# A two-layer latent diffusion block: exponentials ahead of a group's copy and square, key rotaries at later chunks, one pair of expert places in quarters

## The chip, the cores and the metric

The kernel runs on one core of a Trainium2 chip. The metric is the device time of one execution in microseconds, taken as the median of several runs. The profiled execution is one more run of the same program with the hardware profiler on; its engines are TensorE (PE, with its weight loads as PEld), VectorE (DVE), ScalarE (ACT), GpSimd (POOL) and the DMA issuing queue of SyncE (SP).

## What is computed

Two layers over 256 latent tokens and 256 context tokens of width 1024 (the second layer computes only keys and values of the context). In each layer a modulated RMSNorm, one input projection, four mixers side by side (pooling, differential attention, a gating MLP, neighbourhood attention), a gated merge with an output projection, and then a mixture of 16 experts with expert-choice routing. Cut to what the change touches:

```python
dk, dv, nk, nv, dq, nq, pz, su, sv, gz = split_cols(hx @ w_in, COL_SIZES)
k_all = concatenate([dk_c, rope2d(dk, tabs)])          # keys: rotary on the latent half
# differential attention: 4 heads, two maps each, 128 queries at a time
s = einsum('bqhmd,bkhmd->bhmqk', q, k) * DIFF_DH ** -0.5
p = softmax(s); a = p[:, :, 0] - lam * p[:, :, 1]
o = rmsnorm(einsum('bhqk,bkhe->bqhe', a, v), g) * (1.0 - lam_init)
# neighbourhood attention: 8 heads, a bias of the window, softmax over latent and context keys
# experts: y = (silu(x @ w1) * (x @ w3)) @ w2 for the 32 tokens that each of 16 experts picks
```

## The kernel before

**Stages.** For each layer the program runs the input projection in 36 chunks of weights, then 32 merge units, then the output projection, the routing and the experts. Every weight of the projections is split into a high and a low fp32r part: ScalarE copies the high one (`high`, line 1810), VectorE subtracts for the low one (`low`, line 2293), and TensorE runs three products for it. Weights come through a ring of six slots that SP fills in a fixed order; a slot is free when the subtraction (or accumulation) that read it is done. All engines run lists that were written out by hand, in program order, with semaphores between them.

**Projections.** `GROUPS` gives the order su, sv, pz, dk, dv, nk, nv, dq, nq, four chunks each. Groups of form "t" (sv, dv, nv) keep several PSUM tiles open over four chunks, which are copied out after the last one, alternately by VectorE and ScalarE; the next group's chunks take the same four PSUM banks in turn and wait until the copy of each is done. The rotary of two heads of keys or queries is four VectorE steps (lines 2527 to 2530): a shuffle, two products, a sum. In layer 1 `KEY_TURNS` (line 48) says after which chunks the two key rotaries are queued; `w_units` puts each one behind the chunk that follows. In the same stage VectorE also accumulates modulation rows for later (`accumulate`, lines 2312 and 2314), up to two of 1024 columns for each chunk.

**Attention in the merge.** The first 16 merge units carry the attention between their gate and projection matmuls (`unit_events`). A layer has blocks of one query tile and one head (two maps or two heads of 64): first differential, then neighbourhood, four to a group; 32 blocks in layer 0, 16 in layer 1. Step i holds, on TensorE, the scores of block i (line 1371, after the exponentials of block i-1), the values of block i-2, the transposes of the probabilities of block i-1 (`turn`, line 1393). On VectorE it holds the maxima of block i (line 2621, with the window's bias at line 2619 before it in a neighbourhood block) and, ahead of the next step, the normalised probabilities of block i (`probabilities`). On ScalarE it holds the exponentials of block i (line 1989) and the copies of the turned probabilities (line 2006). All values of a group gather in PSUM bank 4. In step 4g+5, when group g is complete, ScalarE copies a differential group to SBUF and squares it in PSUM (lines 1970 and 1971), or copies a neighbourhood group out (line 1975); VectorE then sums the squares (line 2634, in program order right behind the maxima of that step), GpSimd takes the root, VectorE scales the group (line 2581) in step 4g+6, and TensorE turns it in step 4g+7 (line 1426). The values of the next group wait for the sum.

**Experts.** Weights of the experts come in blocks of 2 MB into places of SBUF (nine in layer 0, ten in layer 1); the order of the blocks is fixed, w1, w3 and w2 of two (layer 0) or four (layer 1) experts at a time. The first fill of all places is issued during the mixers. `FIRST_PIECES` (line 36) says in how many pieces each place is released by TensorE after its first use and filled for the second time (`pieces_freed`, `second_loads`, lines 680 and 1010). SP issues pairs of places in order, waiting for each release. For one place of each layer (`AHEAD`) the first half of the first block lies in another buffer, so that only the second half remains to be filled in `second_loads`.

Of the kernel before, what the change touches and what calls it, by code (L numbers as in the profile page):

```python
# [9 lines left out]
T = 256  # L10
# [22 lines left out]
AHEAD = ((5, 3), (9, 3))  # L33
OUTPUT_LOADS = ({0: ((4, 0), (5, 0)), 2: ((4, 1), (5, 1)), 4: ((4, 2), (5, 2))}, {2: ((4, 0), (4, 2))})
OUTPUT_REST = (((4, 3), (5, 3)), ((4, 1), (4, 3)))
FIRST_PIECES = (4, 4, 4, 4, 2, 2, 2, 2, 2, 2)

# [5 lines left out]
HALF_SWAP = [i ^ 16 for i in range(32)]  # L45
TURN_BANKS = (2, 3, 7)
OPEN, OPEN_BANKS, OPEN_MODS = 4, (0, 4, 1, 5), (6, 3)
KEY_TURNS = (("dv", 1), ("nk", 0))
POOL_AFTER = (("dq", 2), ("dq", 3), ("nq", 0), ("nq", 1))
NW = 4 * len(GROUPS)  # L50
NC_ALL = NW + NBR * KD + KD
# [80 lines left out]
def w_units(l):  # L132
# [5 lines left out]
    for i, (name, kind, col) in enumerate(GROUPS):  # L138
        wide = name in KV or streams(l) == 2
        tiles = 4 if wide else 2  # L140
        for ch in range(4):
# [20 lines left out]
            if name == "dq" and ch % 2 or name == "dk" and ch % 2 and l == 0:  # L162
                later.append(dict(kind="rope", name=name, pair=ch // 2, by="dve"))
            if l and (name, ch) in KEY_TURNS:
                later.append(dict(kind="rope", name="dk", pair=KEY_TURNS.index((name, ch)), by="dve"))
            if (name, ch) in POOL_AFTER:
# [128 lines left out]
def build(nc, A, out):  # L295
    f32, f32r = mybir.dt.float32, mybir.dt.float32r
    ACT = mybir.ActivationFunctionType
# [5 lines left out]
    with ctx:  # L303
# [3 lines left out]
        def signal(name, *per_layer):  # L307
            return Signal(ctx.enter_context(nc.semaphore(name)), list(per_layer))
# [44 lines left out]
        PS = ctx.enter_context(nc.psum_tensor("PS", [128, 8, 512], f32))  # L353
# [9 lines left out]
        def unit_of(i, n=1):  # L363
            return arena[:, i:i + n, :].rearrange("p a b -> p (a b)")

        region = {nm: unit_of(i).rearrange("p (a b) -> p a b", a=4)
                  for nm, i in (("pz", 0), ("dq", 1), ("su", 2), ("nq", 3), ("sv", 3), ("dk", 4), ("nk", 5),
                                ("dv", 6), ("nv", 7))}
# [91 lines left out]
        on = work[:, 6, :]  # L460
# [109 lines left out]
        tr_made = signal("tr_made", *[len(u) for u, _ in TU])  # L570
        at_act = signal("at_act", *[n["act"] for _, n in TU])
        at_dve = signal("at_dve", *[n["dve"] for _, n in TU])
        pv = signal("pv", *NB)
        NG = [n // 4 for n in NB]
        o_square = signal("o_square", *[n // 2 for n in NG])
# [3 lines left out]
        o_norm = signal("o_norm", *NG)  # L579
# [79 lines left out]
        def place_at(l, q):  # L659

            P = ESLOT + EXTRA[l]
            if q < ROUNDS[l] * P:
                return q % P, q // P
            q -= ROUNDS[l] * P
            return q % ESLOT, ROUNDS[l] + q // ESLOT

        def uses(l, p):

            return sum(place_at(l, q)[0] == p for q in range(6 * E))
# [10 lines left out]
        def pieces_freed(p, u):  # L680


            return FIRST_PIECES[p] if u == 0 else 1

        def loads_upto(l, p, u):
# [4 lines left out]
            if p in AHEAD[l]:  # L690
                in_pieces.append(p)
                n += 1 if u == 0 else -(FIRST_PIECES[p] // 2) + 1
            return (PIECES if p in in_pieces else 1) + n
# [12 lines left out]
        def freed_before(l, p):  # L706


            return sum(uses(m, p) + FIRST_PIECES[p] - 1 for m in range(l) if uses(m, p))

# [128 lines left out]
        def _(sync):  # L839
# [78 lines left out]
            for l in range(L):  # L918
# [9 lines left out]
                def freed(i, n, at_):  # L928


                    p, u = place_at(l, 6 * G * at_ + n)
                    return place_freed[p], (i - at_) * G + freed_before(l, p) + FIRST_PIECES[p] - 1 + u

# [76 lines left out]
                def second_loads(p0, p1):  # L1010


                    for c in range(FIRST_PIECES[p0]):
                        for p in range(p0, p1):
                            if p in AHEAD[l] and c < FIRST_PIECES[p] // 2:
                                continue
# [768 lines left out]
        def _(act):  # L1785
# [116 lines left out]
            for l in range(L):  # L1902
# [17 lines left out]
                for u in units:  # L1920
# [8 lines left out]
                    if u["kind"] == "pool":  # L1929
                        g = u["g"]  # L1930
# [4 lines left out]
                    if u["kind"] == "tile":  # L1935
                        act.wait_ge(*(chunk_sum.at(l, u["q"] + 1) if u["last"] else tile_sum.at(l, u["sums"])))
                        o, w = region[u["name"]][:, u["m"], :], 512
                    else:
                        act.wait_ge(*chunk_sum.at(l, u["q"] + 1))
                        w = u["tokens"]  # L1940
                        o = region[u["name"]][:, u["ch"], 0:w]
# [10 lines left out]
                blocks, nb = BL[l], NB[l]  # L1952
                tr, tr_n = TU[l]

                def attention(i_):

                    for u in tr:
                        if u["slot"] == i_ and u["kind"] == "o":
                            _, s, qt, _ = blocks[4 * u["g"]]
                            act.wait_ge(*tr_made.at(l, u["t"] + 1))  # L1960
                            act.wait_ge(*lam_step.at(l, 2))
                            nc.scalar.activation(region["dq"][:, :, s * T + qt * 128:s * T + (qt + 1) * 128],
                                                 PS[:, TURN_BANKS[u["t"] % 3], :].rearrange("p (a b) -> p a b", a=4),
                                                 ACT.Copy, scale=subg).then_inc(at_act.sem, 1)
                    g = (i_ - 5) // 4
                    if (i_ - 5) % 4 == 0 and 0 <= g < NG[l] and blocks[4 * g][0] == "diff":
                        act.wait_ge(*pv.at(l, 4 * g + 4))
                        if g >= 1:
                            act.wait_ge(*tr_made.at(l, [u["t"] for u in tr if u["kind"] == "o" and u["g"] == g - 1][0] + 1))
                        nc.scalar.activation(on, PS[:, 4, :], ACT.Copy)  # L1970
                        nc.scalar.activation(PS[:, 4, :], PS[:, 4, :], ACT.Square).then_inc(o_square.sem, 1)
                    elif (i_ - 5) % 4 == 0 and 0 <= g < NG[l]:
                        _, s, qt, _ = blocks[4 * g]
                        act.wait_ge(*pv.at(l, 4 * g + 4))
                        nc.scalar.activation(region["nq"][:, :, s * T + qt * 128:s * T + (qt + 1) * 128],
                                             PS[:, 4, :].rearrange("p (a b) -> p a b", a=4)[:, :, ::-1], ACT.Copy)\
                            .then_inc(o_norm.sem, 1)
                    copies_first = i_ - 1 < nb and i_ >= 1 and blocks[i_ - 1][0] == "na"
                    if copies_first:
                        turned_copies(i_)  # L1980
                    if i_ < nb:
                        kind, s, qt, h = blocks[i_]
                        nk = 2 * T if s == 0 else T
                        act.wait_ge(*maxes.at(l, i_ + 1))
                        if i_ >= 2:
                            t_last = max(u["t"] for u in tr if u["kind"] == "p" and u["b"] == i_ - 2)
                            act.wait_ge(*tr_made.at(l, t_last + 1))
                        for a in range(2):
                            ins = nc.scalar.activation(p_t[:, i_ % 2, a, 0:nk], PS[:, a, 0:nk], ACT.Exp,  # L1989
                                                       bias=nmx[:, i_ % 2, a:a + 1],  # L1990
                                                       accum_out=rs[:, i_ % 2, a:a + 1])
                        ins.then_inc(exps.sem, 1)
                    if not copies_first:
                        turned_copies(i_)

                def turned_copies(i_):

                    for u in tr:
                        if u["slot"] == i_ and u["by"] == "act" and u["kind"] == "p":
                            b = u["b"]  # L2000
                            nkt = 4 if blocks[b][1] == 0 else 2
                            act.wait_ge(*tr_made.at(l, u["t"] + 1))
                            readers = [v["b"] for v in tr[:u["t"]] if v["kind"] == "p" and v["t"] % 2 == u["t"] % 2]
                            if readers:
                                act.wait_ge(*pv.at(l, readers[-1] + 1))
                            nc.scalar.activation(at[:, u["t"] % 2, 0:nkt * 128], PS[:, TURN_BANKS[u["t"] % 3], 0:nkt * 128],
                                                 ACT.Copy).then_inc(at_act.sem, 1)
# [976 lines left out]
```

## Time and profile before

| | us |
|---|---|
| median of 3 runs | 1947.17 |
| lowest and highest | 1943.72, 1947.39 |
| the profiled execution | 1947.62 |
| its span, first to last instruction | 1945.8 |
| TensorE busy in the span | 1826.7 (94%) |
| VectorE, ScalarE, GpSimd busy | 822.9, 454.2, 121.1 |

Layer 0's mixers run to about 637 us, its experts to about 1100, layer 1's mixers to about 1487 and its experts to the end. Matmuls are pipelined, so a busy TensorE isn't TensorE at its peak; what matters for this change is where it stands still and for whom, which the timeline gives in square brackets ahead of an instruction.

### The profile page before, as it was taken

To read this page: it belongs to the slowest core of one execution; us is meant where nothing else is said; L and a number is where in the kernel's file an instruction comes from. 1 tells how busy PE (TensorE), PEld (TensorE's weight loads), DVE (VectorE), ACT (ScalarE), POOL (GpSimd) and SP (SyncE) were. 2 spreads that over 40 slices of the span, in tenths; PEclk is the share of its full clock that TensorE was granted. 3 is DMA by queue.
4 is the path that set the end of the run, shared out by engine and by line. 5 is a ranking of instruction groups with operands and counts; after the bars stand their busy time and mean duration, and the time that the engine had idled before them with its cause. 6 is when DMAs were issued, how large, how long until landed. Compare 5 with 4: busy or idle time off the path is not lost. (4 is left out here: it accounts for less than half of the span.)

```text
span 1945.8 us, 26825 instructions
## 1 busy us (share of the span) xinstructions
PE 1826.7 (94%) x11180; PEld 1090.5 (56%) x11180; DVE 822.9 (42%) x1250; ACT 454.2 (23%) x802; POOL 121.1 (6%) x137
## 2 busy tenths in 40 slices
PE   8999999999999999999989999999999998878786
PEld 5888766678888433333323587877997332222222
DVE  3766655756854322222212467668775010101001
ACT  4222244443222300000000332355443000000001
POOL 2080000000001000000000043000000000000000
PEclk9999999999999999999999999999999999999999
DMA  9635321114748999999999766643598999999997
GB/s 351 228 97 184 124 71 55 59 56 140 250 178 313 373 392 428 426 428 427 429 428 424 276 206 226 211 158 110 207 339 309 404 428 428 428 427 429 427 428 302
DMA packets 92993, 564.60 MB, mean 290 GB/s; under 512 B 10124, under 2 KB 10264, under 8 KB 68952
## 3 DMA queue, kind: packets, MB, share of 16 engines
q1 hardware_dynamic: 91832, 556.60, 72.9%
q0 software_dynamic: 512, 4.40, 0.6%
q10 hardware_dynamic: 544, 2.10, 0.3%
q8 instruction: 79, 1.29, 0.3%
q14 instruction: 26, 0.21, 0.0%
HBM read 561.99 MB, written 1.06 MB: 289 GB/s over the span
## 5 line engine op out<-in xcount | busy, mean ns | idle before, releaser
L1100 PE MATMUL PS<-hTr,wr 128*128 128x512 f32 (+1 forms) x2688 | 517.2, 348 | 5.5 <-DVE arena L2558 2.1
L1100 PEld LDWEIGHTS PS<-hTr,wr 128*128 128x128 f32 x2688 | 427.1, 190 | 73.2 <-issue 10.1
L1686 PE MATMUL PS<-arena 128*32 128x512 f32 x1560 | 286.6, 605 | 44.1 <-DMA e_wr<-in_moe_w 21.8
L2293 DVE TENSOR_TENSOR wr<-ring_par,wr 128x1024 fp32r<-128x1024 f32 x148 | 187.2, 1265 | 136.6 <-ACT wr L1810 136.0
L1810 ACT ACTIVATE wr<-ring_par 128x1024 fp32r<-128x1024 f32 x148 | 156.4, 1057 | 271.7 <-PE PS L1100 267.3
L1686 PEld LDWEIGHTS PS<-arena 128*32 128x32 f32 x1560 | 79.8, 111 | 236.1 <-issue 220.3
L1100 PE MATMUL PS<-wr,hTr 128*128 128x512 f32 x816 | 188.5, 391 | 0.0
L2841 DVE TENSOR_TENSOR x_work<-x_work,PS 128x512 f32<-128x512 f32 x72 | 45.8, 684 | 330.6 <-PE PS L1100 330.6
L1100 PEld LDWEIGHTS PS<-wr,hTr 128*128 128x128 f32 x816 | 151.8, 188 | 33.3 <-issue 0.9
L1686 PE MATMUL PS<-e_h,arena 128*32 128x512 f32 x720 | 124.8, 608 | 14.9 <-DMA e_h<-in_moe_w 14.7
L1686 PE MATMUL PS<-e_wr,arena 128*32 128x512 f32 x392 | 124.5, 609 | 0.4 <-PE PS L1686 0.4
L1686 PE MATMUL PS<-arena,nab 128*32 128x512 f32 x480 | 110.9, 597 | 9.2 <-DMA e_wr<-in_moe_w 6.1
L2119 ACT ACTIVATE arena<-PS 128x512 f32<-128x512 f32 x24 | 13.0, 595 | 408.9 <-PE PS L1686 408.8
L2869 DVE TENSOR_TENSOR nab<-PS,arena 128x512 f32<-128x512 f32 x24 | 15.5, 686 | 210.3 <-PE PS L1686 210.3
L1686 PE MATMUL PS<-e_h,nab 128*32 128x512 f32 x608 | 92.5, 593 | 6.5 <-DMA e_h<-in_moe_w 5.9
L1686 PEld LDWEIGHTS PS<-e_h,arena 128*32 128x32 f32 x720 | 36.3, 112 | 89.0 <-issue 89.0
L2314 DVE SCALAR_TENSOR_TENSOR spare<-ring_par,cond,spare 128x1024 f32<-128x1024 f32 x63 | 80.9, 1311 | 1.3
L2681 DVE SCALAR_TENSOR_TENSOR x_work<-x_work,PS 128x512 f32<-128x512 f32 (+1 forms) x56 | 32.1, 573 | 106.4 <-PE PS L1100 106.3
L2049 ACT ACTIVATE x_work<-PS 128x512 f32<-128x512 f32 (+1 forms) x64 | 31.5, 491 | 176.3 <-PE PS L1100 176.3
L1686 PE MATMUL PS<-e_wr,nab 128*32 128x512 f32 x256 | 72.5, 601 | 0.0
L1989 ACT ACTIVATE x_work<-PS,small 128x512 f32<-128x512 f32 (+1 forms) x96 | 58.2, 614 | 61.1 <-DVE small L2621 60.7
L1686 PEld LDWEIGHTS PS<-arena,nab 128*32 128x32 f32 x480 | 29.4, 110 | 75.4 <-issue 73.5
(250 smaller groups left out, 1947.1 us busy)
## 6 DMA issues: line engine op xcount, KB each, us to landing
arena<-in_moe_w SPq DMA_DIRECT2D x71, 2048.0 KB, 17.3
e_h<-in_moe_w SPq DMA_DIRECT2D x42, 2048.0 KB, 19.1
ring_par<-in_w_in SPq DMA_DIRECT2D x136, 512.0 KB, 4.2
ring_par<-in_w_mod SPq DMA_DIRECT2D x94, 512.0 KB, 4.6
e_wr<-in_moe_w SPq DMA_DIRECT2D x22, 2048.0 KB, 20.5
arena<-in_moe_w SPq DMA_DIRECT2D x36, 512.0 KB, 6.4
ring_par<-in_w_br SPq DMA_DIRECT2D x64, 256.0 KB, 3.5
e_h<-in_moe_w SPq DMA_DIRECT2D x32, 512.0 KB, 12.8
```

The source lines that it names most:

```text
L1100: return nc.tensor.matmul(o, a, b, start=first, stop=last)
L1686: ins = nc.tensor.matmul(PS[r:r + CAP, bank + h, :], src[:, k, r:r + CAP], rows_in(l, 6 * G * at_ + n + g, p, kk)[:, h * 512:(h + 1) * 512 ...
L1810: nc.scalar.activation(wr[:, j % 2, 0, :], ring[:, slot, :], ACT.Copy).then_inc(w_hi.sem, 1)
L1989: ins = nc.scalar.activation(p_t[:, i_ % 2, a, 0:nk], PS[:, a, 0:nk], ACT.Exp, bias=nmx[:, i_ % 2, a:a + 1], accum_out=rs[:, i_ % 2, a:a + 1])
L2049: nc.scalar.activation(sgt[:, n % 2, 0:tok], PS[:, 5, 0:tok], ACT.Tanh, scale=0.5)\
L2119: nc.scalar.activation(sil[:, h * 512:(h + 1) * 512], PS[:, h, :], ACT.Silu)\
L2293: nc.vector.tensor_tensor(wr[:, j % 2, 1, :], ring[:, slot, :], wr[:, j % 2, 0, :].bitcast(f32), ALU.subtract).then_inc(w_lo.sem, 1)
L2314: i = nc.vector.scalar_tensor_tensor(out=o, in0=ring[:, slot, :], scalar=c, in1=o, op0=ALU.mult, op1=ALU.add)
L2681: nc.vector.scalar_tensor_tensor(out=dst, in0=sgt[:, n % 2, 0:tok], scalar=1.0, in1=PS[:, 6, 0:tok], op0=ALU.add, op1=ALU.mult)\
L2841: nc.vector.tensor_tensor(xs_, xs_, PS[:, comb_bank(l, j, h) + s, :], ALU.add)\
L2869: nc.vector.tensor_tensor(ysb[:, h * 512:(h + 1) * 512], PS[:, 4 + h, :], g2r[:, h * 512:(h + 1) * 512], ALU.mult).then_inc(y_ready.sem, 1)
```

## The change

Three edits. On ScalarE the whole branch that copies and squares (or copies out) the finished group moves from ahead of the turned copies and exponentials of its step to behind the exponentials; where the turned copies come after the exponentials, the branch stands between the two. In layer 1 the two key rotaries are queued after the first two neighbourhood value chunks in place of the second value chunk and the first neighbourhood key chunk, so they run after chunks nv 1 and nv 2 and no longer after dv 2 and nk 1. Places 8 and 9 of the experts are released and refilled after their first use in four pieces in place of two.

```diff
-FIRST_PIECES = (4, 4, 4, 4, 2, 2, 2, 2, 2, 2)
+FIRST_PIECES = (4, 4, 4, 4, 2, 2, 2, 2, 4, 4)
-KEY_TURNS = (("dv", 1), ("nk", 0))
+KEY_TURNS = (("nv", 0), ("nv", 1))
@@ ScalarE, attention(i_)
-                    g = (i_ - 5) // 4
-                    if (i_ - 5) % 4 == 0 and 0 <= g < NG[l] and blocks[4 * g][0] == "diff":
-                        act.wait_ge(*pv.at(l, 4 * g + 4))
-                        if g >= 1:
-                            act.wait_ge(*tr_made.at(l, [u["t"] for u in tr if u["kind"] == "o" and u["g"] == g - 1][0] + 1))
-                        nc.scalar.activation(on, PS[:, 4, :], ACT.Copy)
-                        nc.scalar.activation(PS[:, 4, :], PS[:, 4, :], ACT.Square).then_inc(o_square.sem, 1)
-                    elif (i_ - 5) % 4 == 0 and 0 <= g < NG[l]:
...
                     copies_first = i_ - 1 < nb and i_ >= 1 and blocks[i_ - 1][0] == "na"
                     if copies_first:
                         turned_copies(i_)
                     if i_ < nb:
...
                             ins = nc.scalar.activation(p_t[:, i_ % 2, a, 0:nk], PS[:, a, 0:nk], ACT.Exp,
...
                         ins.then_inc(exps.sem, 1)
+                    g = (i_ - 5) // 4
+                    if (i_ - 5) % 4 == 0 and 0 <= g < NG[l] and blocks[4 * g][0] == "diff":
...
+                    elif (i_ - 5) % 4 == 0 and 0 <= g < NG[l]:
...
                     if not copies_first:
                         turned_copies(i_)
```

## Rows read from the trace of the kernel before

**Rows 1.** Stages: us, busy us (instructions) by engine, granted clock, DMA share, GB/s.

```profile
300.00:420.00 120.00, 119.01 (x672) 82.86 (x671) 77.31 (x146) 54.34 (x137) 4.51 (x3) 1.00 0.19 62
700.00:1050.00 350.00, 327.10 (x2724) 109.02 (x2716) 76.07 (x136) 22.39 (x35) 0.00 (x0) 0.99 1.00 425
1280.00:1390.00 110.00, 107.62 (x830) 90.05 (x829) 80.89 (x135) 57.45 (x124) 3.06 (x2) 1.00 0.36 128
```

**Rows 2.** Timeline, layer 1's last value chunk: start, us, engine, line, operation, [idle before <-releaser].

```profile
1191.09 0.73 DVE L2527 STREAM_SHUFFLE x_work<-arena 128x512 f32<-128x512 f32 x1
...
1194.04 1.29 DVE L2558 COPY arena<-PS 128x512 f32<-128x512 f32 x2
...
1194.79 12.79 PE L1100 MATMUL PS<-hTr,wr 128*128 128x512 f32 x48 [2.06 <-DVE arena L2558]
```

**Rows 3.** Windows of 2 us after it: TensorE busy, granted clock, DMA share, GB/s.

```profile
1194.00:1196.00 2.00, 1.21 (x4) 0.84 0.93 379
1196.00:1198.00 2.00, 2.00 (x6) 0.50 0.34 57
1198.00:1200.00 2.00, 2.00 (x9) 0.81 0.88 303
```

**Rows 4.** Timeline, layer 1's last neighbourhood value chunks.

```profile
1233.05 2.66 DVE L2314 SCALAR_TENSOR_TENSOR spare<-ring_par,cond,spare 128x1024 f32<-128x1024 f32 x2
...
1237.87 1.23 DVE L2293 TENSOR_TENSOR wr<-ring_par,wr 128x1024 fp32r<-128x1024 f32 x1 [2.16 <-ACT wr L1810]
...
1241.96 5.91 PE L1100 MATMUL PS<-hTr,wr 128*128 128x256 f32 x48
```

**Rows 5.** Timeline, layer 1, attention step 5.

```profile
1304.20 1.22 DVE L2621 TENSOR_REDUCE small<-PS 128x2 f32<-128x1024 f32 x1 [0.57 <-PE PS L1100]
...
1305.28 0.60 ACT L1970 ACTIVATE x_work<-PS 128x512 f32<-128x512 f32 x1 [2.55 <-PE PS L1100]
...
1305.77 0.59 ACT L1971 ACTIVATE PS<-PS 128x512 f32<-128x512 f32 x1
...
1306.40 0.69 DVE L2634 TENSOR_REDUCE small<-PS 128x4 f32<-128x512 f32 x1 [0.97 <-ACT PS L1971]
...
1306.94 0.69 ACT L1989 ACTIVATE x_work<-PS,small 128x512 f32<-128x512 f32 x1
...
1307.77 1.13 PE L1100 MATMUL PS<-arena 64*128 64x512 f32 x4 [0.67 <-ACT x_work L1989]
...
1310.05 0.66 PE L1393 MATMUL PS<-cst,x_work 128*128 128x128 f32 x4
```

**Rows 6.** Timeline, layer 0, attention step 13.

```profile
324.20 0.69 DVE L2621 TENSOR_REDUCE small<-PS 128x2 f32<-128x512 f32 x1 [0.23 <-DVE x_work L2681]
...
324.97 0.59 ACT L1971 ACTIVATE PS<-PS 128x512 f32<-128x512 f32 x1
...
325.93 0.47 ACT L1989 ACTIVATE x_work<-PS,small 128x256 f32<-128x256 f32 x1
...
328.85 0.44 PE L1393 MATMUL PS<-cst,x_work 128*128 128x128 f32 x2 [0.15 <-DVE x_work L2598]
```

**Rows 7.** Timeline, layer 0, attention steps 17 to 19.

```profile
347.06 1.23 DVE L2621 TENSOR_REDUCE small<-PS 128x2 f32<-128x1024 f32 x1
...
348.32 0.62 ACT L1971 ACTIVATE PS<-PS 128x512 f32<-128x512 f32 x1
...
357.60 0.66 PE L1426 MATMUL PS<-cst,x_work 128*128 128x128 f32 x4 [0.83 <-DVE x_work L2581]
```

**Rows 8.** Timeline, layer 1, attention steps 9 to 11.

```profile
1329.88 0.68 DVE L2634 TENSOR_REDUCE small<-PS 128x4 f32<-128x512 f32 x1
...
1339.61 0.60 PE L1426 MATMUL PS<-cst,x_work 128*128 128x128 f32 x4
```

**Rows 9.** Windows in the experts, columns as in rows 3.

```profile
705.00:710.00 5.00, 4.64 (x48) 1.00 1.00 336
1520.00:1525.00 5.00, 5.00 (x28) 1.00 1.03 419
```

More of the change, by code:

```diff
@@ L1964, in attention @@
                                                  ACT.Copy, scale=subg).then_inc(at_act.sem, 1)
-                    g = (i_ - 5) // 4
-                    if (i_ - 5) % 4 == 0 and 0 <= g < NG[l] and blocks[4 * g][0] == "diff":
-                        act.wait_ge(*pv.at(l, 4 * g + 4))
-                        if g >= 1:
-                            act.wait_ge(*tr_made.at(l, [u["t"] for u in tr if u["kind"] == "o" and u["g"] == g - 1][0] + 1))
-                        nc.scalar.activation(on, PS[:, 4, :], ACT.Copy)
-                        nc.scalar.activation(PS[:, 4, :], PS[:, 4, :], ACT.Square).then_inc(o_square.sem, 1)
-                    elif (i_ - 5) % 4 == 0 and 0 <= g < NG[l]:
[L1973 to L1977, printed above, removed]
                     copies_first = i_ - 1 < nb and i_ >= 1 and blocks[i_ - 1][0] == "na"
@@ L1992, in attention @@
                         ins.then_inc(exps.sem, 1)
+                    g = (i_ - 5) // 4
+                    if (i_ - 5) % 4 == 0 and 0 <= g < NG[l] and blocks[4 * g][0] == "diff":
+                        act.wait_ge(*pv.at(l, 4 * g + 4))
+                        if g >= 1:
+                            act.wait_ge(*tr_made.at(l, [u["t"] for u in tr if u["kind"] == "o" and u["g"] == g - 1][0] + 1))
+                        nc.scalar.activation(on, PS[:, 4, :], ACT.Copy)
+                        nc.scalar.activation(PS[:, 4, :], PS[:, 4, :], ACT.Square).then_inc(o_square.sem, 1)
+                    elif (i_ - 5) % 4 == 0 and 0 <= g < NG[l]:
+                        _, s, qt, _ = blocks[4 * g]
+                        act.wait_ge(*pv.at(l, 4 * g + 4))
+                        nc.scalar.activation(region["nq"][:, :, s * T + qt * 128:s * T + (qt + 1) * 128],
+                                             PS[:, 4, :].rearrange("p (a b) -> p a b", a=4)[:, :, ::-1], ACT.Copy)\
+                            .then_inc(o_norm.sem, 1)
                     if not copies_first:
```

## The prediction

> **What bounds the kernel now.** I read the busy time by stages first: in layer 0's attention and merge TensorE works 119 of 120 us, in layer 1's 107.6 of 110, and over layer 0's experts the DMA queues move 425 GB/s without a break [rows 1]. So up to the experts TensorE's own instruction stream sets the time, and in the experts the stream of weights does. The second view, the timeline of layer 1's projections, has the one wait of TensorE that is long there: 2.06 us at 1194.79, ended by a VectorE copy of a value tile that had stood behind a key rotary [rows 2]. The third, granted clock in stretches of 2 us, shows what follows it: 0.84, 0.50 and 0.81, so part of it at 1.2 GHz [rows 3]. The fourth, the timeline around each copy and square of a finished group, shows how close VectorE's softmax work is to TensorE's next transposes [rows 5 to 8]. A delay of TensorE ahead of the experts should reach the end whole: each expert place is reloaded when TensorE frees it, and in layer 0 the stream still has holes at 705 to 710 (336 GB/s) that end with such a release [rows 9].
>
> **Part A, the exponentials ahead.** In step 4g+5 of the attention ScalarE copied group g (0.5), squared it (0.6) and then took that step's exponentials. Nothing is added or removed; the square now ends later, by the time of the exponentials. On VectorE the sum of that square (line 2634) stands, in program order, ahead of the next weight subtraction and of the same step's normalised probabilities, which TensorE transposes next. So VectorE's wait moves, and with it the probabilities. All six such steps of the differential groups (four in layer 0, two in layer 1), by their rows:
>
> Layer 1, step 5 [rows 5]. The maxima end at 1304.20 + 1.22 = 1305.42. New: two exponentials, 2 x 0.69 = 1.38, then copy and square, 1305.28 to 1305.77 + 0.59 = 1.08; square done at 1307.88 against 1306.36, 1.52 later. What follows on VectorE up to the probabilities was back to back, and TensorE's transposes began at 1310.05 as soon as they were there. So they begin 1.52 later. The score matmuls ahead of them no longer wait 0.67 for the exponentials, but TensorE then waits behind them: the 0.67 is not a gain on top. Cost 1.52.
>
> Layer 0, step 13 [rows 6]. Maxima end at 324.89; exponentials of 256 keys 2 x 0.47 = 0.94; copy and square 1.08; done at 326.91 against 324.97 + 0.59 = 325.56. The transposes at 328.85 already waited 0.15 for the probabilities. Cost 1.35.
>
> Layer 0, step 17 [rows 7]. Maxima end at 348.29, so the square ends at 348.29 + 1.38 + 1.08 = 350.75 against 348.94, 1.81 later. VectorE is behind there all through the next step, and TensorE waits 0.83 at 357.60 for the normalised group, the end of that backlog. Between 0.8 (VectorE has some short waits that give time back) and 1.81; I take 1.4.
>
> Layer 1, step 9 [rows 8]. The block here has a neighbourhood bias, so its maxima are late as at step 17, and the sum starts later by about as much, 1.8; but VectorE waits for ScalarE several times before TensorE asks for the group at 1339.61, without a wait now. Between 0 and 1.8; I take 0.5, nearer the lower end.
>
> Layer 0, steps 5 and 9: the eight projection matmuls, or twelve of the gates, lie between and VectorE is idle after; 0, or 1.35 each if that cover is too thin. The four steps that copy a neighbourhood group have no sum behind them, and their exponentials waited for the maxima anyway: 0. The order of the turned probabilities' copies behind the square stays, and ends at the same time. Sum of A: 1.52 + 1.35 + 1.4 + 0.5 = +4.8; from -0.7 (only the score wait of rows 5 counts) to +9.3 (all in full).
>
> **Part B, the key rotaries.** A rotary is four steps on VectorE, 1191.09 to 1194.04, 2.95 us [rows 2]. Without it the value tile's copy starts at 1191.09 and TensorE finds its bank free: the 2.06 goes, and with it the slow clock, 2 x (0.16 + 0.50 + 0.19) = 1.70 us of full clock [rows 3]. Next late there would be the weight subtraction for the next chunk, which has been done before. The second rotary's old place had no wait of TensorE behind it. In their new places both lie ahead of the last value tiles: after the accumulations, 1233.05 + 2.66 = 1235.71, come rotary 2.95, subtraction 1.23, rotary 2.95, copy 0.65 (half of rows 2's pair), which ends at 1243.5, while TensorE began the next group at 1241.96 [rows 4]. The next group's first bank is that of this copy, so a new wait of about 1.55 us stands there; both sides move earlier alike, since ScalarE's and VectorE's work there follows TensorE's chunks. The ring's DMA issues move with the subtractions and are not late. The wait is shorter than the one that went with a clock drop, so I give it none. Sum of B: -2.06 - 1.70 + 1.55 = -2.2; between -3.8 (no new wait) and +1.0 (clock not regained, and the new wait as long as a whole rotary).
>
> **Part C, quarters.** Places 8 and 9 are released and reloaded in 512 KB quarters: in layer 0 place 8 alone, in layer 1 both (of place 9 only its second half). Its first piece can go out about half a piece's time earlier. In layer 0 that fills a hole in the stream, but the hole at 705 to 710 follows, which ends when TensorE frees the next place; what is moved earlier is idle there [rows 9]. In layer 1 the stream is full by then. Two more issues on SP per layer, behind nothing. Cost 0 to 0.5, or a gain up to 1.2 (one 512 KB transfer at 425 GB/s) if that hole closes too; I take +0.1: while pieces are in flight the stream moves 419 GB/s [rows 9] against 425 [rows 1], over 3 MB 0.1 us. The Trainium skill (DMA: Bandwidth & Descriptors, Measured) asks for 1 MiB or more in a DMA for three quarters of the peak rate. By that rule 512 KB pieces would run at under 330 GB/s, an estimate from that page, and 3 MB would lose over 2 us; the row with several pieces in flight does not agree, and I go by the row.
>
> **Sum.** +4.8 - 2.2 + 0.1 = +2.7 us. On the profiled execution (1947.62; its span 1945.8 and 1.8 around it) that makes 1950.3; it lies 0.45 above the median of the runs, so the forecast is 1947.2 + 2.7 = 1949.9, 0.14% more.
>
> **Rivals.**
> (1) Slower by the clock: the new waits of TensorE, 1.55 at the query chunks and some 1.7 to 2.2 at layer 1's step 5 (the old 0.67 and the new 1.52), are near the 2.06 that a drop followed. From a wait of that length on, each costs 1.7 more: 1949.9 + 1.7 = 1951.6, with two 1953.3. For it: rows 3. Against: the waits of 0.67 and 0.83 have full clock [rows 1, 5, 7]; nothing between is seen in these stages.
> (2) VectorE isn't what TensorE waits for (its sum is covered): A gives the 0.67 back, B its 2.2: 1947.2 - 2.8 = 1944.4. Against: rows 5 and 6, where the transposes start as the probabilities end.
> (3) Layer 0's 2.75 is swallowed by the expert stream: 1949.9 - 2.75 = 1947.2. It needs the first reloads not to hang on TensorE; rows 9 speak against it.
> (4) A as in (2) and B with no new wait: 1947.2 - 0.7 - 3.8 = 1942.7. Against it also rows 4.
>
> **How the numbers follow.** Chances: forecast 0.50 (own range 1947.5 to 1951.5), (1) 0.20, (2) 0.10, (3) 0.10, (4) 0.10. What can be told from no change here is about 0.2%, 3.9 us. (4) is faster: 0.10. (1) and the upper 0.12 of the forecast are slower: 0.32. The rest is 0.58. The range leaves out (4) and the upper tail of (1): 1944.0 to 1953.5.
>
> **What would show it.** Of A: the sum at line 2634 starts 1.3 to 1.9 later after its scores; waits of TensorE for VectorE of over 1 us at the transposes of layer 0's step 14 and layer 1's step 6; the wait at turning out the last group of layer 0 grows from 0.83 to over 1.5; no wait of 0.67 at layer 1's score. Of B: no wait and full clock at the first neighbourhood key chunk, one of 1 to 2 us at the first query chunk. Of C: the expert stream of both layers as before from its last hole on. I am wrong if TensorE's idle time in both attention stages doesn't rise by 3 us or more, if the new wait at the query chunks is missing, or if layer 0's experts start later and end at the same time.

## The result, and the profile after

| | us |
|---|---|
| changed kernel, median of 20 runs | 1950.41 (1947.87 to 1955.10) |
| kernel before, median of 20 runs | 1946.07 (1943.72 to 1948.67) |
| ratio, 95% interval | 1.0022 [1.0015, 1.0028] |
| the profiled execution of the changed kernel | 1948.44 (its span 1946.6) |

The change makes the kernel 4.3 us slower, with an interval of 2.9 to 5.5 us. The forecast was +2.7, at 1949.9, in a range of 1944.0 to 1953.5. The two profiled executions lie only 0.8 us apart, so the difference has to be looked for by stages. Five instructions mark them: the first turn of probabilities in layer 0 (line 1393), the first instruction of its experts (1606), the first of layer 1's projections (1200), and the same two lines in layer 1. Timeline of TensorE, kernel before:

```profile
252.87 0.66 PE L1393 MATMUL PS<-cst,x_work 128*128 128x128 f32 x4
...
649.34 2.80 PE L1606 MATMUL PS<-x_work,selp 128*64 128x512 f32 x12
...
1103.34 1.04 PE L1200 MATMUL PS<-cst,x_work 128*128 128x128 f32 x8
1280.02 0.66 PE L1393 MATMUL PS<-cst,x_work 128*128 128x128 f32 x4
...
1501.47 2.81 PE L1606 MATMUL PS<-x_work,selp 128*128 128x512 f32 x6
```

The same, changed kernel:

```profile
252.85 0.66 PE L1393 MATMUL PS<-cst,x_work 128*128 128x128 f32 x4
...
652.04 2.37 PE L1606 MATMUL PS<-x_work,selp 128*64 128x512 f32 x10
...
1104.43 1.04 PE L1200 MATMUL PS<-cst,x_work 128*128 128x128 f32 x8
1278.99 0.66 PE L1393 MATMUL PS<-cst,x_work 128*128 128x128 f32 x4
...
1502.69 2.81 PE L1606 MATMUL PS<-x_work,selp 128*128 128x512 f32 x6
```

From mark to mark: layer 0's attention and merge 649.34 - 252.87 = 396.5 before and 399.2 after (+2.7), its experts 454.0 and 452.4 (-1.6), layer 1's projections 176.7 and 174.6 (-2.1), its attention and merge 221.4 and 223.7 (+2.3). The -1.6 of the experts is not the change's, as the repeats below show.

**Part A, layer 0.** Timeline of the changed kernel at step 13 and from step 17 on, to set beside [rows 6] and [rows 7]; square brackets give the idle time ahead of an instruction and what ended it. The exponentials are line 1976 now, copy and square 1985 and 1986:

```profile
324.18 0.69 DVE L2621 TENSOR_REDUCE small<-PS 128x2 f32<-128x512 f32 x1 [0.23 <-DVE x_work L2681]
...
326.30 0.60 ACT L1986 ACTIVATE PS<-PS 128x512 f32<-128x512 f32 x1
...
326.93 0.69 DVE L2634 TENSOR_REDUCE small<-PS 128x4 f32<-128x512 f32 x1 [2.06 <-ACT PS L1986]
...
329.64 0.48 DVE L2598 SCALAR_TENSOR_TENSOR x_work<-x_work,small 128x256 f32<-128x256 f32 x1
...
330.18 0.44 PE L1393 MATMUL PS<-cst,x_work 128*128 128x128 f32 x2 [1.50 <-DVE x_work L2598]
...
352.13 0.69 DVE L2634 TENSOR_REDUCE small<-PS 128x4 f32<-128x512 f32 x1 [1.91 <-ACT PS L1986]
...
354.67 1.09 PE L1393 MATMUL PS<-cst,x_work 128*128 128x128 f32 x8 [0.41 <-DVE x_work L2605]
...
360.31 0.65 PE L1426 MATMUL PS<-cst,x_work 128*128 128x128 f32 x4 [1.80 <-DVE x_work L2581]
```

VectorE stands still for 2.06 and 1.91 us at the sum, with the subtraction and the probabilities behind it, and TensorE pays for it three times.

**Part A, layer 1.** Steps 5 and 10 to 11, beside [rows 5] and [rows 8]:

```profile
1303.16 1.22 DVE L2621 TENSOR_REDUCE small<-PS 128x2 f32<-128x1024 f32 x1 [0.57 <-PE PS L1100]
...
1306.88 0.69 DVE L2634 TENSOR_REDUCE small<-PS 128x4 f32<-128x512 f32 x1 [2.49 <-ACT PS L1986]
...
1307.62 1.16 PE L1100 MATMUL PS<-arena,x_work 128*128 128x128 f32 x8 [0.49 <-DVE small L2634]
...
1310.53 0.66 PE L1393 MATMUL PS<-cst,x_work 128*128 128x128 f32 x4 [1.75 <-DVE x_work L2598]
...
1340.64 0.66 PE L1426 MATMUL PS<-cst,x_work 128*128 128x128 f32 x4 [0.31 <-DVE x_work L2581]
```

The wait of 0.67 for the exponentials [rows 5] is gone, and 0.49 for the sum and 1.75 for the probabilities stand in its place.

**Part B.** The first neighbourhood key chunk, its clock in windows of 2 us (columns as in [rows 3], with the weight loads and the other engines between), and the first query chunk:

```profile
1192.17 1.28 DVE L2558 COPY arena<-PS 128x512 f32<-128x512 f32 x2
...
1193.74 2.60 PE L1100 MATMUL PS<-hTr,wr 128*128 128x512 f32 x10
```

```profile
1195.00:1197.00 2.00, 2.00 (x10) 1.64 (x9) 1.90 (x3) 0.00 (x0) 0.00 (x0) 1.00 0.97 356
```

```profile
1239.34 0.69 DVE L2530 TENSOR_TENSOR arena<-arena,x_work 128x512 f32<-128x512 f32 x1
1240.07 1.29 DVE L2558 COPY arena<-PS 128x512 f32<-128x512 f32 x2
...
1240.81 2.41 PE L1100 MATMUL PS<-hTr,wr 128*128 128x256 f32 x18 [1.31 <-DVE arena L2558]
```

No bracket at 1193.74, where 2.06 stood before [rows 2], and full clock behind it (1.00, that is 2.4 GHz; 0.50 is 1.2 GHz, called half clock below). At the query chunks TensorE now waits 1.31 us for the copy of the value tile that stands behind the second rotary.

**Part C.** Layer 0's stream around the reload of place 8, the kernel before:

```profile
695.00:700.00 5.00, 5.00 (x52) 1.48 (x48) 0.00 (x0) 0.00 (x0) 0.00 (x0) 1.00 0.78 249
700.00:705.00 5.00, 5.00 (x52) 1.51 (x48) 0.00 (x0) 0.00 (x0) 0.00 (x0) 1.00 0.96 372
```

The changed kernel:

```profile
695.00:700.00 5.00, 5.00 (x52) 1.49 (x48) 1.71 (x3) 1.26 (x1) 0.00 (x0) 1.00 0.94 354
700.00:705.00 5.00, 5.00 (x52) 1.56 (x48) 0.00 (x0) 0.00 (x0) 0.00 (x0) 1.00 0.89 302
705.00:710.00 5.00, 4.64 (x44) 1.28 (x40) 1.49 (x4) 0.00 (x0) 0.00 (x0) 1.00 1.03 410
```

The low window is 695 to 700 before (249 GB/s) and 700 to 705 after (302), with layer 0 running 2.7 us later, so this pair doesn't show what the quarters do by themselves; c_only below does. The 336 of [rows 9] at 705 to 710 is no mark of the kernel before: in its repeats the same window has 397 and 377. Over the experts the stream stays at 425 GB/s, as in [rows 1].

### The profile page after: what moved, and what is told of

It is laid out like the page before. It is cut to its first block and busy times, and to the rows that moved or that the text cites. A ratio compares the mean times of both kernels' runs of the same rounds, so it can differ in the third digit from the quotient of the medians.

```text
span 1946.6 us, 26830 instructions
## 1 busy us (share of the span) xinstructions
PE 1826.8 (94%) x11180; PEld 1090.3 (56%) x11180; DVE 823.3 (42%) x1250; ACT 453.9 (23%) x802; POOL 121.3 (6%) x137
## 5 line engine op out<-in xcount | busy, mean ns | idle before, releaser
L1100 PEld LDWEIGHTS PS<-hTr,wr 128*128 128x128 f32 x2688 | 425.9, 189 | 72.3 <-issue 10.1
L2049 ACT ACTIVATE x_work<-PS 128x512 f32<-128x512 f32 (+1 forms) x64 | 31.5, 492 | 175.0 <-PE PS L1100 175.0
```

The lines of the kernel that those rows point to most:

```text
L1100: return nc.tensor.matmul(o, a, b, start=first, stop=last)
L2049: nc.scalar.activation(sgt[:, n % 2, 0:tok], PS[:, 5, 0:tok], ACT.Tanh, scale=0.5)\
```

## The experiments

The theory at this point: A costs 5 us, because VectorE's in-order wait for the square moves behind the exponentials; B gains 2.1 in an execution that has the slow clock behind the old wait; C does nothing. Each part alone comes first, then A by layers and with VectorE's sum moved, then B at other chunks, then repeats. All are edits of the kernel before. The table gives the ratio of their runs to those of the kernel before on the same chip, and in the profiled execution the three stages, from mark to mark as above.

| kernel | median, us (runs) | ratio, interval | layer 0 attention, merge | layer 1 projections | layer 1 attention, merge |
|---|---|---|---|---|---|
| before | 1946.07 (20) | | 396.5 | 176.7 | 221.4 |
| changed | 1950.41 (20) | 1.0022 [1.0015, 1.0028] | 399.2 | 174.6 | 223.7 |
| a_only | 1954.07 (5) | 1.0039 [1.0025, 1.0052] | 399.2 | 176.7 | 223.7 |
| a_only_2 | 1952.70 (7) | 1.0037 [1.0025, 1.0048] | 400.8 | 176.7 | 223.9 |
| b_only | 1944.56 (11) | 0.9992 [0.9983, 1.0001] | 396.5 | 174.6 | 221.5 |
| c_only | 1947.08 (11) | 1.0006 [0.9997, 1.0015] | 396.5 | 175.0 | 221.4 |
| a_sum_later | 1948.52 (11) | 1.0015 [1.0006, 1.0024] | 395.9 | 175.1 | 222.8 |
| a_layer0 | 1949.76 (11) | 1.0017 [1.0008, 1.0026] | 399.2 | 176.7 | 222.2 |
| a_layer1 | 1948.60 (11) | 1.0009 [1.0000, 1.0018] | 396.5 | 175.1 | 223.7 |
| b_early | 1943.62 (11) | 0.9985 [0.9976, 0.9994] | 396.5 | 173.0 | 221.4 |
| best | 1943.67 (11) | 0.9983 [0.9974, 0.9992] | 395.9 | 173.0 | 221.8 |
| before_2, before_3 | one run each | | 396.5, 396.5 | 176.7, 175.1 | 221.4, 221.4 |
| after_2 | one run | | 399.2 | 174.5 | 223.7 |

**The exponentials ahead, alone (a_only).** The change with both constants as before:

```diff
 FIRST_PIECES = (4, 4, 4, 4, 2, 2, 2, 2, 2, 2)
 KEY_TURNS = (("dv", 1), ("nk", 0))
```

> Only the exponentials ahead of the group's copy and square. The theory of VectorE's order (the sum of the square at line 2634 stands ahead of the next probabilities) expects 4.8 us more than before, ratio 1.002 to 1.003, with new waits of TensorE for VectorE of about 1.5 us at layer 0's step 14, 0.4 and 0.9 at steps 18 and 19, and 1.5 to 1.8 at layer 1's step 6, and with the 2.06 us wait at layer 1's first neighbourhood key chunk still there. If the loss is made by the rotaries or the quarters, this kernel is within 1 us of before; if layer 0's part is swallowed by the expert stream, it is 2 us slower.

Both attention stages are as long as with the whole change, so A alone lengthens them, by 2.7 and 2.3 us. The runs stood 8 us above the kernel before, 3 more than the stages say (interval 4.9 to 10.1 us, which just holds the 5.0); for that it was run again below.

**The rotaries alone (b_only).**

```diff
-KEY_TURNS = (("dv", 1), ("nk", 0))
+KEY_TURNS = (("nv", 0), ("nv", 1))
```

> Only the key rotaries at the later value chunks. Expected: the wait of 2.06 us at the first neighbourhood key chunk is gone, a new one of 1.3 us stands at the first query chunk: 0.75 us less than before where no slow clock followed the old wait, 2.4 us less where one did, so a ratio of 0.9987 to 0.9997. If the rotaries cost more in their new place than in the old one, it is 1 us slower.

The stage takes 174.6 us and the median is 1.5 us lower, with an interval that just reaches 1. That is less than the 2.1 of the two profiled executions. The other kernels show why: those with the old rotary places take 176.7 us in some executions and 175.1 in others.

**The quarters alone (c_only).**

```diff
-FIRST_PIECES = (4, 4, 4, 4, 2, 2, 2, 2, 2, 2)
+FIRST_PIECES = (4, 4, 4, 4, 2, 2, 2, 2, 4, 4)
```

> Only places 8 and 9 in quarters. Expected within 0.5 us of before. The theory that layer 0's stream gains by the earlier pieces expects the waits of TensorE for weights in layer 0's experts (from 870 us on) to come about 1 us later with respect to TensorE's start of the experts than they do now and the whole 1 us less; the rule of large transfers expects 1 to 2 us more.

```profile
695.00:700.00 5.00, 5.00 (x52) 1.56 (x48) 0.58 (x1) 0.10 (x1) 0.00 (x0) 1.00 0.94 327
700.00:705.00 5.00, 5.00 (x52) 1.51 (x48) 0.00 (x0) 0.00 (x0) 0.00 (x0) 1.00 0.92 318
```

SP issues the four pieces of place 8 from 695.26 to 700.4, each as TensorE frees it, and a piece lands about 5 us after its issue. So the reload begins to fill the first of the two windows (327 GB/s in place of 249) and leaves less for the second (318 in place of 372); over both the mean is 322 against 310 before, and 315 and 319 in before's repeats. Layer 0's experts take 454.6 us, as against 452.2 to 454.0 in the three profiles of before, so the gain of 1 us does not show, and the median is 1.0 us higher with an interval from -0.6 to 2.9, which tells no loss either. The Trainium skill (DMA: Bandwidth & Descriptors, Measured) wants 1 MiB or more for three quarters of the peak rate; with several pieces of 512 KB in flight at the start of layer 1's experts the stream of before moves 419 GB/s [rows 9], so the rows here show no such loss.

**VectorE's sum behind the next probabilities (a_sum_later).** As a_only, with the sum taken out of the step:

```diff
                         if after[0] == "att":
                             probabilities(after[1])
+                            group_sum(after[1] - 1)
```

> As a_only, but on VectorE the sum of the square (and the mean behind it) stands behind the next probabilities in place of ahead of them. If VectorE's order is what makes the loss, TensorE's new waits shrink to a few tenths (layer 0 step 14: 0.3, step 18: 0, layer 1 step 6: values wait to about 0.3 later than before) and the kernel is within 1 us of before, 4 us under a_only. If ScalarE's order by itself makes it (turned copies, gates or weight copies that come later), it is as slow as a_only.

TensorE's waits over 0.4 us in both attention stages that the kernel before doesn't have so:

```profile
357.11 0.66 PE L1426 MATMUL PS<-cst,x_work 128*128 128x128 f32 x4 [0.72 <-DVE x_work L2581]
...
1306.03 1.16 PE L1100 MATMUL PS<-arena,x_work 128*128 128x128 f32 x8 [1.09 <-DVE small L2636]
...
1331.16 1.09 PE L1417 MATMUL PS<-x_work,arena 128*64 128x128 f32 x16 [0.83 <-DVE small L2636]
```

In layer 0 the order that cost 2.7 us now gains 0.6 (395.9). So it is not the exponentials on ScalarE that cost there, but the place of VectorE's wait, ahead of the probabilities. In layer 1 the cost shrinks from 2.3 to 1.4 but stays: there the next thing TensorE asks for is the values of the next group, which need the sum themselves. By the waits it is 1.09 - 0.67 + 0.83 = 1.25; the rest is half clock just ahead of the last mark, told below. The median was expected within 1 us of the kernel before and is 2.4 us above it, interval 1.2 to 4.7, while the stages add to 0.8. The profiled execution is the fastest of the eleven runs (1946.09), so its stages can't show what the others lose; what makes the rest stays open.

**One layer at a time (a_layer0, a_layer1).** The branch becomes a function, called at one place or the other:

```diff
+                    if not (l == 0):
+                        group_copied(i_)
                     copies_first = i_ - 1 < nb and i_ >= 1 and blocks[i_ - 1][0] == "na"
...
                         ins.then_inc(exps.sem, 1)
+                    if l == 0:
+                        group_copied(i_)
```

> The exponentials stand ahead of the group's copy and square in layer 0 alone; layer 1, the key rotaries and the expert pieces are as in the kernel before. Theory: the attention and merge of layer 0 take 2.7 us longer (first turn of probabilities to first expert matmul 399.2 us in place of 396.5, as in the kernel that has the order in both layers), with TensorE waiting 1.5 us for VectorE at the transposes of step 14 and 1.8 us for the scaled last group; layer 1 shows no wait over 1.3 us at its transposes (step 6), and its stage stays at 221.4. All of it reaches the end: ratio about 1.0014. Rival, the expert stream swallows it: the same waits, but the time is within 0.5 us of the kernel before, and the second half of layer 0's experts is shorter by 2 us or more.

> The exponentials stand ahead of the group's copy and square in layer 1 alone. Theory: layer 0 is as before (its wait for the scaled last group 0.8 us, no wait of 1.5 us at step 14), layer 1's attention and merge take 2.3 us longer (223.7 us in place of 221.4), with waits of TensorE of 1.75 us at the transposes of step 6 and 0.5 us at the values of its first neighbourhood blocks; ratio about 1.0012. Rival, the layers' costs add to more than their sum by stages (the kernel with the order in both layers was 8 us longer in its few runs, its stages together 5.0): then this one and the one with layer 0 alone stand together 7 us or more above the kernel before.

Each layer has its own waits and none of the other's. Layer 1's stage in a_layer0 (222.2) is 0.7 longer by a single gap of TensorE, 0.73 us at 1425.29, for which the profile names no engine. Layer 0 alone costs 3.2 us in the medians (2.7 by its stage), layer 1 alone 2.0 (2.3). In the profiled execution of a_layer0 the experts take no less than before (1107.07 - 653.02 = 454.1 us, as against 454.0), so the delay of layer 0 reaches the end and is not swallowed by the stream.

**The rotaries at the key chunks (b_early).** Earlier than in the change: behind the second and third neighbourhood key chunks, where no value tile is to be copied:

```diff
-KEY_TURNS = (("dv", 1), ("nk", 0))
+KEY_TURNS = (("nk", 0), ("nk", 1))
```

> Only the key rotaries are moved, both by less than in the change: they run after the neighbourhood key chunks nk 1 and nk 2, not after dv 2 and nk 1. Theory: the wait of 2.06 us at the first neighbourhood key chunk goes, and with it the half clock that followed it in some executions; the first query chunk has no wait of 1.3 us, since no rotary stands ahead of the neighbourhood value tiles' copies. The stage from the first projection chunk of layer 1 to the first turn of probabilities takes 173.0 us (176.7 with a slow clock, 175.1 without; 174.55 where the rotaries stand at the value chunks); ratio 0.998 to 0.999. Rival, the second rotary delays VectorE's subtraction for the next chunk: a wait of TensorE of 1 us or more at a neighbourhood key or value chunk, and a stage of 174 us or more.

```profile
1193.10 4.19 PE L1100 MATMUL PS<-hTr,wr 128*128 128x512 f32 x17
...
1237.54 0.69 DVE L2558 COPY arena<-PS 128x512 f32<-128x512 f32 x1 [1.10 <-PE PS L1100]
1238.70 2.56 PE L1100 MATMUL PS<-hTr,wr 128*128 128x256 f32 x20
```

Neither the first neighbourhood key chunk nor the first query chunk has a wait, and VectorE is the one that waits at 1237.54. The stage takes 173.0 us, 1.6 less than with the change's places, and the median is 3.0 us below the kernel before. So the change took away the right wait and paid for it at the next value tiles without need.

**Layer 0's order with the later sum, and the earlier rotaries (best).** Layer 0 as in a_sum_later, layer 1 as before, KEY_TURNS as in b_early:

> Layer 0 has the exponentials ahead of the group's copy and square and the sum of the squares on VectorE behind the next normalised probabilities; layer 1 has the old order; the key rotaries run after nk 1 and nk 2. Theory: layer 0's attention and merge 395.9 us (0.6 less than before), layer 1's projection to the first turn 173.0 us (2.1 less, or 3.7 less than an execution with the slow clock), layer 1's attention and merge 221.4 as before; together 2.6 to 4.3 us less, ratio 0.9978 to 0.9987. Rival, the gains are given back behind the mixers: the same stages, but a time within 1 us of the kernel before, with the expert stages longer by as much.

The stages came as expected (395.9, 173.0, 221.8, of which 0.4 is half clock just ahead of the last mark, told below), and the ratio is the lowest of all, 0.9983. Its median is that of b_early, though: the 0.6 us of layer 0 are too little for these runs to show. Both are faster than the two kernels compared here.

**Repeats (before_2, before_3, a_only_2, after_2).** Nothing edited:

> The kernel before, unchanged, profiled once more, to see whether the half clock behind the wait of 2.06 us at the first neighbourhood key chunk belongs to the kernel or to the execution. If it belongs to the kernel: 1.2 GHz again some 1.4 us behind the wait, and 176.7 us from layer 1's first projection chunk to its first turn of probabilities. If to the execution: as likely full clock and 175.1 us, all else the same.

> A second repeat of the kernel before, unchanged. If the half clock behind the 2.06 us wait belongs to the kernel, it is there in both repeats (176.7 us from layer 1's first projection chunk to its first turn); if to the execution, with about even chances in each (176.7 or 175.1 us).

```profile
1197.00:1199.00 2.00, 2.00 (x6) 1.55 (x5) 1.85 (x2) 0.00 (x0) 0.00 (x0) 0.50 0.84 199
```

```profile
1195.00:1197.00 2.00, 2.00 (x11) 1.65 (x10) 1.90 (x3) 0.00 (x0) 0.00 (x0) 1.00 0.38 59
```

The first line is from before_2, the second from before_3, beginning 2.3 and 1.4 us behind the start of the same matmuls (1194.70 and 1193.58): 1.2 GHz in one, 2.4 in the other, 176.7 and 175.1 us for the stage. Over the nine profiled executions that have the old wait of 2.06 us, half clock followed it in five (before, before_2, a_only, a_only_2, a_layer0). It belongs to the execution, not to the kernel, and costs 176.69 - 175.07 = 1.62 us where it comes.

> The kernel with the exponentials ahead in both layers and nothing else changed, timed again, since its first five runs stood 8 us above the kernel before, while its stages are 5.0 us longer and the two kernels with the order in one layer each add up to 5.2. If the stages tell all: ratio 1.0025 to 1.0030, the rest of the first time being the spread of the opening and of the experts' stages. Rival, the two delays together cost more than each alone: ratio 1.0035 or more again, and a stage of this profile that is longer than in both kernels with one layer by 1 us or more.

The ratio was 1.0037, after 1.0039 the first time: the rival's number. And layer 0's stage is 1.6 us longer than in any other kernel with this order. The reason for the longer stage is in the clock behind the 1.80 us wait for the scaled group. Timeline, then windows of 2 us:

```profile
360.15 0.66 PE L1426 MATMUL PS<-cst,x_work 128*128 128x128 f32 x4 [1.80 <-DVE x_work L2581]
```

```profile
360.00:362.00 2.00, 1.85 (x8) 0.72 (x8) 1.15 (x4) 1.07 (x3) 0.00 (x0) 0.84 0.04 15
362.00:364.00 2.00, 2.00 (x18) 1.57 (x16) 1.66 (x2) 0.00 (x0) 0.00 (x0) 0.50 0.00 0
```

So one of A's new waits can itself be followed by half clock; no wait in this profile is longer than in the kernels with one layer, so nothing shows that the two delays multiply.

Half clock also came at a place that lies mostly behind the last mark, where layer 1's routing passes to the experts. The kernel before, then a_only, then a_only in a window of 2 us:

```profile
1499.14 0.29 PE L1585 MATMUL PS<-cst,arena 16*128 16x16 f32 x2 [0.89 <-DVE arena L2777]
...
1501.47 2.81 PE L1606 MATMUL PS<-x_work,selp 128*128 128x512 f32 x6
```

```profile
1505.71 0.29 PE L1585 MATMUL PS<-cst,arena 16*128 16x16 f32 x2 [0.90 <-DVE arena L2777]
...
1508.04 4.40 PE L1606 MATMUL PS<-x_work,selp 128*128 128x512 f32 x6
```

```profile
1508.00:1510.00 2.00, 2.00 (x4) 0.96 (x4) 0.00 (x0) 0.00 (x0) 0.00 (x0) 0.50 0.05 20
```

The same six matmuls take 4.40 us in a_only, 4.17 in a_only_2, 4.16 in a_sum_later and 3.92 in best, and 2.81 in the other ten profiled executions, though the wait of 0.89 or 0.90 us ahead of them stands in all fourteen. From that mark to the end of the span these four take 444.7 to 445.8 us and the ten others 443.4 to 444.8. So a_only's profiled execution, 8.0 us longer than that of before, has 5.0 in its two attention stages, 1.4 behind the last mark, 1.3 ahead of the first, where no edit reaches, and 0.3 in layer 0's experts.

> The changed kernel, unchanged, profiled once more, to see whether its new waits of TensorE (1.5 and 1.8 us in layer 0's attention, 1.3 us at the first query chunk, 1.75 us in layer 1's attention) are ever followed by half clock, as the 1.80 us wait was in one execution of the kernel with the exponentials ahead alone. If they are: layer 0's attention and merge 400.8 us in place of 399.2, or layer 1's 225.3 in place of 223.7. If that was something else: 399.2 and 223.7 and full clock, with 174.6 from layer 1's first projection chunk to its first turn either way.

After_2 has the same waits (1.50, 1.80, 1.31, 1.75) with full clock behind all of them. From the start of layer 0's experts to layer 1's first projections it takes 455.1 us and before_3 452.2, the other way round than in the first pair of profiles: the -1.6 there was spread. Of the five profiled executions with the 1.80 us wait one had the half clock, of the five with the 1.75 us wait in layer 1 none. How far half clock fills the gap between a_only's 7 to 8 us and the 5.0 of its stages stays open; both intervals (from 4.9 us) just hold the 5.0.

## Why the prediction was right, and where it was off

**Bound.** The changed kernel's windows in layer 0's merge and, shifted by the 1.03 us that layer 1's attention begins earlier, in layer 1's, beside [rows 1]:

```profile
300.00:420.00 120.00, 116.28 (x660) 80.62 (x659) 75.96 (x143) 53.20 (x133) 4.46 (x3) 1.00 0.19 60
1278.97:1388.97 110.00, 105.60 (x813) 87.88 (x812) 79.55 (x134) 56.50 (x122) 3.16 (x2) 1.00 0.37 126
```

TensorE is busy for 116.3 us in place of 119.0, and for 105.6 in place of 107.6: its idle time grows by 2.7 and 2.0 us, which is the stages' loss but for 0.2. Together 4.75 us, where the prediction had asked for 3 or more. As predicted, a delay ahead of the experts reaches the end: a_layer0, with 2.7 us more in layer 0 alone, is 3.2 us slower.

**Part A, layer 1, step 5.** Predicted 1.52, with the 0.67 not a gain on top. Measured 0.49 + 1.75 - 0.67 = 1.57, and from the start of the maxima to the start of the sum 3.72 us against 2.20 [rows 5], 1.52 more. The one thing not foreseen is that part of it falls on the next group's values, ahead of the transposes; they wait for the sum too.

**Step 13.** Predicted 1.35; measured 1.50 - 0.15 = 1.35. **Step 17.** Taken as 1.4 between 0.8 and 1.81; measured 0.41 + 1.80 - 0.83 = 1.38. **Layer 1, step 9.** Taken as 0.5; the scaled group is 0.31 late, and a gap of 0.20, for which the profile names no engine, stands 7 us later; it is in every profile with the order in layer 1 and the old place of the sum (0.19 to 0.21), and in before it isn't. **Layer 0, steps 5 and 9.** Taken as 0: steps 13 and 17 give 2.73 of the stage's 2.7. The sum of A was to be +4.8; the stages give 2.7 + 2.3 = 5.0. Two bounds were added up a little wide: all of A in full is +9.2, not +9.3, and the dear end of B -2.06 + 2.95 = +0.9, not +1.0; nothing hangs on either.

**Part B.** Predicted -2.06 - 1.70 + 1.55 = -2.2. The wait went, the clock came back and the new wait is 1.31; the stage is 2.1 us shorter than in the profiled execution of before. The step that was off is the term of the clock, -1.70: its size holds (1.62), but it was taken as part of every execution, and it is there in five of nine. Against an execution without it, B gives 175.07 - 174.55 = 0.5 us. Weighted, B is worth 0.5 + 5/9 x 1.62 = 1.4 us, which is what b_only's median shows (1.5).

**Part C.** Predicted +0.1; what c_only shows, 1.0 [-0.6 to 2.9], can't be told from it. The reading of [rows 9] did not hold: the 336 GB/s that were taken for the next hole are not there in before's repeats (397 and 377), and the low window lies at 695 to 700, where place 8 itself is released. As predicted, the earlier pieces bring nothing that can be told.

**The sum.** With B at -1.4 and half clock behind the 1.80 us wait in one execution of five (0.3), the parts add to 5.0 - 1.4 + 0.3 = +3.9 us, against a measured 4.3 [2.9 to 5.5]; the prediction's +2.7 is a little under that interval, by the clock term that it credited in full. Counted from 1947.17, the median of the three runs at hand, its time came out close to the measured one partly by luck: the median of 20 runs of before is 1.1 us lower.

**The rivals.** (1), slower by the clock, has its mechanism in one execution of five at the 1.80 us wait, not at the waits it named; the price, 1.6, was right. (2) fails on the waits for VectorE that stand in the timeline. (3) fails on a_layer0. (4) fails on the 1.31 us wait, but b_early shows that a move of the rotaries without it was to be had.

## What to carry to other kernels

When an in-order engine gets work earlier, ask what it makes later, and which engine has a wait for that in the middle of its list: here ScalarE's exponentials took away a wait of 0.67 us that came back as longer ones, and VectorE's wait for the square held up the work that TensorE wanted next. Move the waiting instruction with the work (in layer 0 that turned the loss of 2.7 into a gain of 0.6), or, where the next work needs the waiting instruction itself, as in layer 1, not at all. When a wait is taken away by moving work past it, look for a place whose next consumer is far off. When a slow clock shows in one profiled execution, profile a second one before booking it as a gain.

## What the runs showed of the hardware

A wait of TensorE of 2.06 us was followed by 1.2 GHz in five of nine executions of the same instructions, one of 1.80 us in one of five, and those of 1.75 (five executions), 1.50 (five) and 1.31 us (three) never. Length alone doesn't tell: at layer 1's routing, where no wait is longer than 0.90 us but several stand close together (0.47, 0.90 and 0.28 within 6 us), it came in four of fourteen. Whether it comes differs from execution to execution of one program: before had it behind the 2.06 us in two profiles of three. It costs about 1.6 us each time in the stages where it could be measured. The opening and the waits for weights inside the experts are left aside here.

Executions of one program also differ in stages that the edits don't touch: the way to the first turn of probabilities took 252.7 to 254.4 us, layer 0's experts from mark to mark 452.2 to 455.1, and layer 1's experts to the end of the span 443.4 to 445.8 in the profiled executions, in no order that follows the edits (layer 0's experts: 452.4 and 455.1 in two executions of the changed kernel). That is why two profiled executions can lie 0.8 us apart where the medians lie 4.3 apart, and why stages have to be compared one by one. But for the half clock at the start of layer 1's experts, what sets this spread was not tried.
